# Two units of step 2 ahead of the first second-product, in the causal FFNs of a ten-stage transformer kernel

**Profile.** One profiled execution on the slowest core, in us unless ns is written; L12 is line 12 of the kernel. 1 busy time (PEld: TensorE's weight loads), 2 busy tenths in 40 slices (PEclk: granted clock), 3 DMA queues, 4 the chain that ended last, 5 costly groups with the idle time before them and its releaser, 6 DMA issues.

```text
span 1573.1 us, 30181 instructions
## 1 busy us (share of the span) xinstructions
PE 1546.2 (98%) x12792; PEld 1498.9 (95%) x12792; DVE 1146.3 (73%) x1382; ACT 909.9 (58%) x1213; POOL 158.5 (10%) x91
## 2 busy tenths in 40 slices
PE   7999999999999999999999999999999999999998
PEld 7899999999999999899899999999889899999998
DVE  6768777888977788678458875678767647776666
ACT  6566545698666556456564744456645655644444
POOL 0211211100012110000031100010000013011010
PEclk9999999999999999999999999999999999999999
DMA  9345555444456545424245555544532334555552
GB/s 314 127 142 186 188 189 185 164 161 160 170 179 210 182 170 188 143 99 135 81 153 176 188 187 187 187 161 161 176 137 90 110 112 161 188 188 199 178 187 78
DMA packets 38412, 258.73 MB, mean 164 GB/s; under 512 B 4768, under 2 KB 5408, under 8 KB 7840
## 3 DMA queue, kind: packets, MB, share of 16 engines
q1 hardware_dynamic: 37872, 255.33, 47.1%
q10 hardware_dynamic: 432, 1.84, 0.3%
HBM read 256.10 MB, written 1.05 MB: 163 GB/s over the span
## 4 chain that ended last, share of the span: by engine, by line
PE 82%; issue 11%; ACT 3%; DVE 2%; POOL 1%; DMA 0%; SPq 0%; POOLq 0%; ACTq 0%; DVEq 0%
PE bank L1710 25%; PE bank L1711 24%; PE bank L1712 24%; PE bank L2018 3%; PE bank L1971 3%; PE bank L1990 2%; ACT w_hi L483 1%; PE bank L1941 1%; PE bank L1914 1%; DVE w_lo L990 1%; POOL y_lo L1632 0%; DMA x<-XT 0%; DVE h_lo L1005 0%; ACT h_hi L503 0%; ACT sq L641 0%
## 5 line engine op out<-in xcount | busy, mean ns | idle before, releaser
L1710 PE MATMUL bank<-h_hi,w_hi 128*128 128x256 f32 x2640 | 752.9, 285 | 12.4 <-DVE h_lo L1005 9.4
L1711 PE MATMUL bank<-h_lo,w_hi 128*128 128x256 f32 x2640 | 743.1, 281 | 0.0
L1712 PE MATMUL bank<-h_hi,w_lo 128*128 128x256 f32 x2640 | 742.3, 281 | 0.0
L990 DVE TENSOR_TENSOR w_lo<-raw,w_hi 128x2048 fp32r<-128x2048 f32 x237 | 550.7, 2326 | 171.3 <-ACT w_hi L483 170.5
L483 ACT ACTIVATE w_hi<-raw 128x2048 fp32r<-128x2048 f32 x237 | 452.9, 1912 | 239.9 <-PE bank L1712 239.9
L1710 PEld LDWEIGHTS bank<-h_hi,w_hi 128*128 128x128 f32 x2640 | 497.6, 189 | 24.6 <-issue 21.0
L1712 PEld LDWEIGHTS bank<-h_hi,w_lo 128*128 128x128 f32 x2640 | 501.0, 190 | 0.0
L1711 PEld LDWEIGHTS bank<-h_lo,w_hi 128*128 128x128 f32 x2640 | 497.2, 188 | 0.3
L1710 PE MATMUL bank<-y_hi,w_hi 128*128 128x256 f32 x1040 | 296.3, 285 | 7.0 <-POOL y_lo L1632 4.9
L1711 PE MATMUL bank<-y_lo,w_hi 128*128 128x256 f32 x1040 | 292.9, 282 | 0.0
L1712 PE MATMUL bank<-y_hi,w_lo 128*128 128x256 f32 x1040 | 292.7, 281 | 0.0
(11 more groups left out here) (227 smaller groups left out, 1343.4 us busy)
## 6 DMA issues: line engine op xcount, KB each, us to landing
raw<-W SPq DMA_DIRECT2D x237, 1024.0 KB, 4.9
raw<-W SPq DMA_DIRECT2D x4, 512.0 KB, 7.0
wide<-RW ACTq DMA_DIRECT2D x1, 1280.0 KB, 7.7
x<-XT SPq DMA_DIRECT2D x4, 256.0 KB, 6.1
OUT<-x SPq DMA_DIRECT2D x4, 256.0 KB, 2.0
wide<-CON SPq DMA_DIRECT2D x1, 768.0 KB, 9.3
val<-PE_T ACTq DMA_DIRECT2D x2, 256.0 KB, 2.7
vec<-VEC SPq DMA_DIRECT2D x1, 390.0 KB, 5.2
```

Of the source, the lines that this page charges most:

```text
L990: V.tensor_tensor(w_lo[:, n0 % NW], raw[:, n0 % NRAW], w_hi[:, n0 % NW].bitcast(F32), ALU.subtract)\
L1710: T.matmul(out, w[0], a[0], start=start, stop=False, **kw)
L1711: T.matmul(out, w[0], a[1], start=False, stop=False, **kw)
L1712: return T.matmul(out, w[1], a[0], start=False, stop=stop, **kw)
```

**Starting point.**

| what | value |
|---|---|
| median of 3 runs | 1574.4 us |
| span of the profiled execution | 1573.1 us |
| TensorE matmul busy | 1546.2 us (98%) |
| VectorE busy | 1146.3 us (73%) |
| ScalarE busy | 909.9 us (58%) |
| GpSimd busy | 158.5 us (10%) |
| TensorE waits for y_lo of GpSimd, whole kernel | 4.9 us, 4 times, longest 2.1 us |
| one steady step of three units (starts of y_lo at 193.97 and 211.01) | 17.04 us |
| steps 0 and 1 of the first causal FFN | about 108 to 143 us |
| the same of the second | about 397 to 435 us |

**Reference program.**

```python
def causal_dwconv(x, w, b):
    K, C = w.shape
    y = lax.conv_general_dilated(
        x, w[:, None, :].astype(x.dtype), window_strides=(1,), padding=[(K - 1, 0)],
        dimension_numbers=('NWC', 'WIO', 'NWC'), feature_group_count=C)
    return y + b.astype(x.dtype)
...
def conv_ffn(h, w_in, conv_w, conv_b, w_out):
    z = causal_dwconv(h @ w_in, conv_w, conv_b)
    u, g = jnp.split(z, 2, axis=-1)
    return (jax.nn.gelu(g) * u) @ w_out
```

**Change tried.** In the causal FFNs TensorE now goes 1a, 1b, 2a, 2b, product of step 0, product of step 1, then 3a, 3b, product of step 2 as before. The weights are loaded in that order. y of step 1 goes to slot 1 of `y_hi` and `y_lo`, and no longer waits for the product of step 0. The waits of VectorE and ScalarE on `w_used` count the units in their new order.

```diff
+FF_CAUSAL_THIRD = {4: 5, 5: 6, 6: 4}
...
+                if kind(a) == "ffn" and u in FF_CAUSAL_THIRD:
+                    return first + B[a] + FF_CAUSAL_THIRD[u]
...
+        def y_slot_of(s, step):
+
+            return 1 if kind(s) == "ffn" and step == 1 else y_slot(step)
...
-                    if s0 and s0 != FF_STEPS - 2:
-
-                        act.wait_ge(sems["w_used"], plus(u + 3, i, 6))
-                    nc.scalar.activation(pair(y_hi[:, y_slot(s0)], 0), pair(qk, 3), ACT.Copy).then_inc(sems["yhi"], 1)
+                    if s0 and y_slot_of(s, s0) == 0:
+
+                        act.wait_ge(sems["w_used"], plus(u + 3 - (causal and s0 == 2), i, 6))
+                    nc.scalar.activation(pair(y_hi[:, y_slot_of(s, s0)], 0), pair(qk, 3), ACT.Copy).then_inc(sems["yhi"], 1)
...
-                    dve.wait_ge(sems["w_used"], plus(u + 1, i, 6))
+                    dve.wait_ge(sems["w_used"], plus(u + 1 - (causal and s0 == 2), i, 6))
...
-                    dve.wait_ge(sems["w_used"], plus(u + 2, i, 6))
+                    dve.wait_ge(sems["w_used"], plus(u + 2 - (causal and s0 == 2), i, 6))
...
+                    a = u - 1 if causal and s0 == 2 else u
                     if s0:
-                        unit(u, i)
+                        unit(a, i)
...
-                    unit(u + 1, i)
+                    b = a + 1
+                    unit(b, i)
...
-                    if s0 and s0 < FF_STEPS - 2:
+                    if causal and s0 == 2:
+
+                        pe.wait_ge(sems["ffy"], done(-1))
+                        onto(s, 0, u + 1, y_parts(0), True, False)
+                        pe.wait_ge(sems["ffy"], done(0))
+                        onto(s, 0, u + 2, y_parts(1), False, False)
+                    elif s0 and s0 < FF_STEPS - 2 and not (causal and s0 == 1):
                         pe.wait_ge(sems["ffy"], done(0))
                         onto(s, 0 if causal else 1, u + 2, y_parts(0), s0 == 1, False, i)
```

More of the change, by code:

```diff
@@ L1635, in ffn @@
                 f = ffs.index(s)
-                with pool.Fori(0, FF_STEPS - 2) as i:
-                    pool.wait_ge(sems["yhi"], i + (FF_STEPS * f + 1))
+                for s0 in range(2):
+                    a = y_slot_of(s, s0)
+                    pool.wait_ge(sems["yhi"], FF_STEPS * f + s0 + 1)
+                    low(pair(y_lo[:, a], 0), pair(qk, 3), pair(y_hi[:, a], 0)).then_inc(sems["ffy"], 1)
+                with pool.Fori(0, FF_STEPS - 4) as i:
+                    pool.wait_ge(sems["yhi"], i + (FF_STEPS * f + 3))
                     low(pair(y_lo[:, 0], 0), pair(qk, 3), pair(y_hi[:, 0], 0)).then_inc(sems["ffy"], 1)
@@ L1841, in step @@
                                 pe.wait_ge(sems["cvg"], done(-1))
-                        column_tile(u, 0, ba[:, 0:S])
-                        column_tile(u, 1, ba[:, S:2 * S]).then_inc(sems["w_used"], 1)
+                        column_tile(a, 0, ba[:, 0:S])
+                        column_tile(a, 1, ba[:, S:2 * S]).then_inc(sems["w_used"], 1)
                     else:
                         first_unit(s, ba)
-                    unit(u + 1, i)
+                    b = a + 1
+                    unit(b, i)
                     if s0 >= 2:
@@ L1851, in step @@
                         pe.wait_ge(sems["rms_done"], NORM[s] + 1)
-                    column_tile(u + 1, 0, bb[:, 0:S])
+                    column_tile(b, 0, bb[:, 0:S])
                     if s0 == 0:
@@ L1856, in step @@
                             embedding_sum(s)
-                    column_tile(u + 1, 1, bb[:, S:2 * S]).then_inc(sems["w_used"], 1)
-                    if s0 and s0 < FF_STEPS - 2:
+                    column_tile(b, 1, bb[:, S:2 * S]).then_inc(sems["w_used"], 1)
+                    if causal and s0 == 2:
[4 more added lines that the diff above has]
+                    elif s0 and s0 < FF_STEPS - 2 and not (causal and s0 == 1):
                         pe.wait_ge(sems["ffy"], done(0))
```

**Outcome.** About level: a run takes 0.2% less time than it did.

The changed kernel takes 1569.8 us (median of 22 runs, 1566.39 to 1573.2). The kernel before, run beside it, takes 1572.73 us (22 runs, 1569.4 to 1575.55). The ratio is 0.998 with a 95% interval of 0.9973 to 0.9988, which on 1572.73 us is 1.9 to 4.2 us. Single executions of either kernel differ by 6 to 7 us, more than the change is worth. The profiled execution after has a span of 1571.1 us.

What follows compares the result with a forecast made beforehand. The prediction took TensorE, its matmuls busy 98% of the span, to bound the kernel. It summed 1574.4 - 3.4 (first causal FFN) + 0.2 (small new waits) = 1571.2 us, range 1569.8 to 1573.6.

Steps and rivals of the forecast that it cites:

- The wait of the first FFN, 1.83 us: First causal FFN: TensorE's 1.83 us wait for the low part of step 0's y goes; about 0.1 us wait appears.
- The dip behind it, 1.70 us in every execution: First causal FFN, behind that wait: granted clock of 0.86, 0.50 and 0.79 loses 1.7 us, expected to go with the wait.
- the 3.2 us predicted: Whole kernel: 3.4 us kept in the first causal FFN, less 0.2 us for small new waits, from 1574.4 to 1571.2 us.
- The second FFN gives 0 to 0.3 us: Second causal FFN: early gain is lost at later waits for y, held up by position geometry and sines; gain 0 to 0.3 us.
- The base of 1574.4 us, the first term of the sum: Whole kernel: time before the change, 1574.4 us, from which the 3.4 us gain was taken to reach 1571.2 us.
- The way to a slower kernel: Short waits in second FFN, or shifted phase elsewhere, bring two dips of 1.7 us: 1576.0 us; slower by over 0.2%, chance 0.05.
- The 0.2 us put into the sum for what small new waits cost: Whole-kernel sum: small new waits were expected to cost 0.2 us, added back against the 3.4 us gain.

**Why the prediction was right or wrong.**

**Main cause.** The time falls because TensorE no longer stands still for 1.83 us in the first causal FFN, where it waited for y of step 0: this part measures 1.67 us in the traces. With the wait goes a stretch at half clock, a dip, that followed it in some executions: this part is an estimate, 0.8 to 1.0 us on average, and no run's time shows it by itself. With the new order in that FFN alone the kernel took 1569.82 us against 1572.62 us, ratio 0.9983 (0.9972 to 0.9994), the same as the whole change (0.998, 0.9973 to 0.9988), and the first five steps of that FFN, measured from y of step 0 to y of step 4, take 60.19 us in both. With the new order in the second FFN alone it took 1572.61 us, ratio 1.0001 (0.9989 to 1.0013).

**The wait of the first FFN, 1.83 us: right.** The prediction said that this wait goes, with a new wait of about 0.1 us for y of step 2 in its place. Steps 0 to 4 of this FFN, from y_lo to y_lo, take 60.19 us after. They took 61.86 us in an execution that had the wait and no dip. That is 1.67 us, with 0.17 us of the new wait left. That y of step 1 would come just in time, and y of step 2 a little late, was read rightly from when GpSimd ends.

**The dip behind it, 1.70 us in every execution: this step failed.** The prediction counted the dip in full because the one profile at hand had it. That same profile had a longer wait, of 2.1 us in the second FFN, without a dip, which the prediction noted and drew nothing from. Where the dip came it cost 63.40 - 61.86 = 1.54 us (steps 0 to 4 with the wait and the dip, less the same with the wait alone). But of four profiles with the wait at this place two had the dip and two had none. With one more wait put into each of 24 FFN steps, 7 of the 12 in the causal FFNs (2.98 us and more) had a dip and 5 had none. With 22 matmuls ahead of each, so that TensorE did not stand still at 11 of these 12 places, none of the 11 had one, where 6 had before. So the wait does bring the dip, but in part of the executions. The term that belongs in the sum is a chance times 1.54 us: with 2 of 4 it is an estimate of 0.8 us, with 6 of 9 (all waits of 1.8 to 2.1 us seen) 1.0 us. The sum is then 1.67 + 0.8 to 1.0 = 2.5 to 2.7 us. The medians differ by 1572.73 - 1569.8 = 2.9 us, with 1.9 to 4.2 us by the interval: this agrees, and so do the 3.2 us predicted. That the 3.2 us came so near is thus no proof of the full dip, and in part luck. The time alone does not tell the two sums apart, and it did not show the dip by itself: with the wait filled with 14 matmuls and all else as before the kernel took 1572.43 us, ratio 1.0001 (0.999 to 1.0012), where the whole dip would have given 0.999. The granted clocks of the single executions do not settle it either. Their mean is 0.99697 over 29 executions of the kernel before and 0.99783 over 12 with the new order in the first FFN alone, which on 1570 us is 4.8 and 3.4 us of lost clock; with the wait filled it is 0.99709 over 11, or 4.6 us. By the scatter of the single executions each of these three is uncertain by 0.3 to 0.5 us. The first two differ by 1.4 us, as they would if a dip went in part of the executions; with the wait filled it is hardly less than before.

**The second FFN gives 0 to 0.3 us: right.** The prediction said that y of step 3 is held up by position geometry and sines on VectorE and ScalarE, so that what is won early is lost at the later waits. y_lo of step 3 starts 51.56 us behind that of step 0 after and 51.53 us before. The first wait of 2.1 us gave way to waits of 0.55 and 0.23 us for the low part of a weight unit and of 0.48 us for y of step 1; that for y of step 2 grew from 0.21 to 0.48 us, and that for y of step 3 stayed at 0.78 us. VectorE works 6.8 us more in these three steps than in the same three of the first FFN, which are 6.35 us shorter, and 9.0 us of its work in them is position geometry. No run took the geometry out, so that it is what holds y up is read from these figures and not shown by an experiment. Even a dip behind the 2.08 us wait, which the profile with the new order in the first FFN alone has, left y_lo of step 3 where it was (467.99 us against 467.96).

**The base of 1574.4 us, the first term of the sum: 1.7 us too high, and this put the time at the edge.** The prediction took its change off a median of three runs. Over 22 runs the kernel before takes 1572.73 us, 1.7 us less. The measured 1569.8 us thus lies at the very lower end of the range of 1569.8 to 1573.6 us, and below the 1571.2 us predicted, while the difference of the two kernels is 2.9 us where 3.2 us was forecast, which is 0.3 us off. The dip counted in full erred the other way, towards too low a time: off the base of 1572.73 us the sum with a chance for the dip gives 1570.0 to 1570.2 us, and the prediction's own 3.2 us give 1569.5 us. A range drawn around a base from three runs of a kernel whose executions spread over 6 us had to be wider below.

**The way to a slower kernel: not seen.** It needed new dips from several short waits. After the change no wait in the two FFNs is longer than 0.8 us, and of the 41 waits from 0.7 to 1.7 us in the profiles of both kernels and the five experiments (past the first 20 us) none has a dip behind it. The 0.2 us put into the sum for what small new waits cost was too much as well: the second FFN lost 0.03 us, and the new wait of the first was 0.17 us where about 0.1 had been counted already.

**What to carry to other kernels.**

Where one engine is busy 98% of the span, look at each wait that is left and ask what comes behind it: the consumer of a late value can be moved behind work that is ready, but this pays only if the producers are not themselves late a few steps on, as GpSimd's y was in the second FFN behind VectorE's extra 6.8 us. A dip of the clock in one profile is an event with a chance, not a fixed cost; several profiles say how often it comes, and if one place gives too few, a kernel with two dozen like it shows it in one profile. For a gain of 0.2% where single executions spread by 0.4%, take the base from as many runs as the result will have.

**What the runs showed of the hardware.**

TensorE's clock fell to the lower of its two levels, 0.50 of full or 1.2 GHz, behind waits as short as 1.83 us, for about 3 us each, at a cost of 1.54 us in the one pair of profiles that can be compared. In seven profiles waits of 1.8 to 2.1 us had this behind them in 6 of 9 occurrences. Ten waits of 2.98 us, alike to 0.01 us and in one execution, had it in 5, in some of them from within the wait on. Waits of 3.78 us and more, past the start of the program, had it in all five cases. That idleness lets the clock down and activity brings it back is what the Trainium skill says too, in TensorE: Matmul & The Clock Gate, section "What's actually happening"; the traces agree with it for the dips at these waits. What decides between two equal waits was not tried here.

The clock also fell in the mixer of the last layer, around 1150 us, with no wait of TensorE ahead of it, in five of the seven profiles: in that before for 1.7 us of loss, after the change for 3.4 us, and with the new order in the first FFN alone not at all. In two of the seven it fell in the mixer of the third layer as well, around 661 us. Both times TensorE has just run matmuls of 32 and 64 rows, where the others have 128. Timeline of TensorE before, whose clock falls at 1154 us:

```profile
1151.91 1.13 PE L1941 MATMUL bank<-crs,con 32*128 32x256 f32 x4
1152.97 1.13 PE L1953 MATMUL bank<-crs,con 64*128 64x256 f32 x4
1154.03 2.08 PE L2259 MATMUL bank<-qk,con 128*128 128x256 f32 x4
```

Whether these matmuls are what lets the clock down was not tried.
